# A second seven-product block in the down projections, with weight sums made by adding DMAs

## The chip, the cores and the metric

The kernel runs on one core of a Trainium2 chip. Five engines work side by side: TensorE (PE, with its weight loads shown as PEld), VectorE (DVE), ScalarE (ACT), GpSimd (POOL) and SyncE (SP). Each runs its instructions in the order of the program, and a wait of one instruction holds back all that stand behind it on that engine. The metric is the time of one execution in microseconds (us), as the median of repeated runs.

## The reference

A residual stream of 256 tokens by 2048 features goes through two layers. Each has a mixer (sliding-window attention and a recurrent branch in the first, stick-breaking attention in the second) and an MLP. The change lies in the MLP alone:

```
def squared_relu_mlp(hn, w_up, w_down):
    return jnp.square(jax.nn.relu(hn @ w_up)) @ w_down
...
        h = h + squared_relu_mlp(rms_norm(h, norm_mlp[layer]), w_up[layer], w_down[layer])
```

`w_up` is 2048 by 8192 and `w_down` 8192 by 2048, in float32. All products are to be accurate to about float32.

## The kernel before

**Products.** To keep float32's accuracy, each operand is split in two: `hi`, its rounding to the matmul format fp32r, and `lo`, the rest. A product is hi·hi + hi·lo + lo·hi. ACT writes `hi` (a copy), and DVE `lo` (a subtraction).

**The ring.** SP loads the weights in pieces of 512 KB into the four slots of `raw`, in the order in which they are used. A piece v goes through: load (SP, which waits until the `lo` of piece v-4 is done, `lo_done`), `hi` (ACT, which waits for the load, `raw_in`, and until PE is done with piece v-4, `pe_count`), `lo` (DVE, waits for `hi_done`), and its matmuls (PE, wait for `lo_done`). ACT and DVE work three pieces ahead of PE (`AHEAD`). Up-projection pieces hold 512 rows by 256 columns, down-projection pieces 256 rows by 512 columns.

**The MLP.** It runs in four chunks of 2048 hidden features. A chunk has four quads of the up projection, of 8 pieces each (`up`), and then the down projection from these 2048 inner rows. In the last chunk of each layer this is done in four plain quads (`down`). In the first three it is done in two pairs (`run_pair`), p = 0 and 1, each of 16 pieces over 1024 output columns. There are so 2 layers x 3 chunks x 2 pairs = 12 pairs.

**A pair.** A piece (n, s) is column half n (512 columns) and row block s (256 inner rows). With both token halves (tb = 0 and 1, 128 tokens each) that is a block of two products, one for each token half. A product is six matmuls of 512 columns (`add_product`). Over the first two row blocks and both column halves, the four pieces form a two-by-two block matrix b11, b12, b21, b22 (b21 is column half 0 of row block 1), and the token halves with the same row blocks a two-by-two a11 to a22. The kernel multiplies these with seven products instead of eight (Winograd's form of Strassen's identity), from sums of the inputs (`x_sums_dve`: S1 to S4) and sums of the weights:

- T1 = b12 - b11, T3 = b22 - b12, T2 = b22 - T1 and T4 = T2 - b21, four subtractions of 128 x 1024 elements on DVE (`w_sum_t1`, `w_sum_t3_t2`, `w_sum_t4`). b12 is used again when its slot in `raw` holds another piece, so SP loads a second copy of it (`w_copy_in`).
- T1 takes the place of piece 0 in the ring. T2, T3 and T4 are split beside the ring (`w_sum_split`, into `w_sum_op`) and have their products behind the pieces 5, 7 and 8 (`SUM_AFTER`).

A pair has 31 products. Pieces 0, 1, 4 and 7 have one product each, the others two. Partial sums go from PSUM into the residual `h` on DVE (`pair_add`, 128 x 512), four times within the block, and four times at the ends of the column halves.

**What sets the order.** Nothing is planned at run time: `PAIR` lists the pieces, and `pair_dve`, `pair_act` and `pair_pe` have the places written out. On DVE the last up quad's own work (`hidden`, group 1: `total`, `relu_sq`, `ff_op`) stands between the `lo` of the pair's piece 2 and that of piece 3.

Of the kernel before, what the change touches and what calls it, by code (L numbers as in the profile page):

```python
# [36 lines left out]
P = 128  # L37
# [13 lines left out]
SPLIT_SLOTS = 4  # L51

# [46 lines left out]
def build(nc, x, rel_bias, norm_mix, even_w_in, even_conv_w, even_conv_b, even_gate_a_w, even_gate_a_b,  # L99
# [30 lines left out]
    with ctx:  # L130
# [26 lines left out]
        rstd_tok = rstd_all[:, S:S + TB]  # L157
        ident = sb("ident", [P, P])
# [135 lines left out]
        w_copy_in, w_sums, w_sum_hi, w_sum_lo = sem("w_copy_in"), sem("w_sums"), sem("w_sum_hi"), sem("w_sum_lo")  # L294
# [1099 lines left out]
        SUM_AT = (0, 1, 0)  # L1394

        def after_pair(Q, v):

            return 10 * Q + (v + 1 if v < 9 else 11 if v == 9 else v + 2 if v < 15 else 20)

        def after_pair_half(Q, n, tb):  # L1400

            return 10 * Q + (10 + tb if n == 0 else 17 + 3 * tb)

        def pair_banks(p):

            return 1 + 2 * p, 2 * p, 2 - 2 * p, 3 - 2 * p

        def load_pair(sp, Q, w, row, col, T):

            for v, (n, s) in enumerate(PAIR):  # L1410
                slot = v % RAW_SLOTS
                if v not in (AT_B11, AT_B21):
                    sp.wait_ge(lo_done, 8 * Q + (v + 1 if v + 1 in (AT_B11, AT_B21) else v) - RAW_SLOTS + 1)
                src = w[bass.ds(row + s * 2 * P, 2 * P), bass.ds(col + n * 2 * GC, 2 * GC)].rearrange("(t p) n -> p t n", p=P)
                sp.dma_start(rows_512(raw[:, slot]), src).then_inc(raw_in[slot], 16)
                if v == AT_B11:
                    src = w[bass.ds(row, 2 * P), bass.ds(col + 2 * GC, 2 * GC)].rearrange("(t p) n -> p t n", p=P)
                    if not (isinstance(T, int) and T == 0):
                        sp.wait_ge(w_sum_lo, 3 * T - 1)
                    sp.dma_start(w_sum[:, 1], src).then_inc(w_copy_in, 16)  # L1420

        def x_sums_dve(dve, C, U):
# [4 lines left out]
            s1, s2, s3, s4 = (x_sum[:, i].rearrange("p (t n) -> p t n", t=2) for i in range(4))  # L1427
            dve.tensor_tensor(s1, a21, a22, ALU.add).then_inc(x_sums, 1)
            dve.tensor_tensor(s3, a11, a21, ALU.subtract).then_inc(x_sums, 1)
            dve.wait_ge(x_sums, 4 * C + 1)  # L1430
            dve.tensor_tensor(s2, s1, a11, ALU.subtract).then_inc(x_sums, 1)
            dve.wait_ge(x_sums, 4 * C + 3)
            dve.tensor_tensor(s4, a12, s2, ALU.subtract).then_inc(x_sums, 1)

        def x_sums_split(which, eng, C):

            if which == "act":
                eng.wait_ge(x_sums, 4 * C + 4)
                if not (isinstance(C, int) and C == 0):
                    eng.wait_ge(sum_pe, 6 * C)  # L1440
                eng.activation(x_sum_op[:, :, 0], x_sum[:], ACT.Copy).then_inc(x_sum_hi, 1)
            else:
                eng.wait_ge(x_sum_hi, C + 1)
                eng.tensor_tensor(x_sum_op[:, :, 1], x_sum[:], x_sum_op[:, :, 0].bitcast(F32), ALU.subtract).then_inc(x_sum_lo, 1)

        def w_sum_t1(dve, Q, T):
            dve.wait_ge(raw_in[0], 16 * (2 * Q + 1))
            dve.wait_ge(raw_in[1], 16 * (2 * Q + 1))
            dve.tensor_tensor(w_sum[:, 0], rows_512(raw[:, 0]), rows_512(raw[:, 1]), ALU.subtract).then_inc(w_sums, 1)

# [403 lines left out]
```

## Time and profile before

| | us |
|---|---|
| median of 3 runs | 2083.76 (2083.52 to 2084.83) |
| profiled execution | 2083.83 |
| its span | 2082.1 |
| PE busy | 2071.0 (99%) |
| DVE busy | 1385.3 (67%) |
| ACT busy | 1062.2 (51%) |
| POOL busy | 51.7 (2%) |

A matmul's record is longer than the distance to the next one (390 ns for 128x512 in the pairs), since matmuls are pipelined. What a product costs is read from the starts of successive matmuls. In the same way the record of an instruction on DVE or ACT ends some 0.1 us after the next one has started, where it did not wait. The granted TensorE clock is 1.00 in nearly the whole span (mean 0.999).

### The profile page before, as it was taken

The page shows a single profiled execution, that of the slowest core. Times are in us where ns is not written, and L with a number is a line of the kernel's source. Part 1 is how long each engine was busy: PE and PEld are TensorE (multiplying, and loading weights), DVE is VectorE, ACT ScalarE, POOL GpSimd, SP SyncE. Part 2 cuts the span into 40 slices and gives each one's busy share as a digit, 9 for nine tenths or more (in the row PEclk, how much of TensorE's full clock was granted, in tenths as well). Part 3 has the DMA queues.
Part 4 walks back from the last instruction along what each step waited for, and adds up shares of the span by engine and source line. Part 5 has one row for each costly group of instructions (what it writes and reads, how often), then busy time and mean ns, then how long its engine had stood idle before and what let it go on. Part 6 is the DMA issues. An engine that isn't in the chain of part 4 may idle for free.

```text
span 2082.1 us, 30055 instructions
## 1 busy us (share of the span) xinstructions
PE 2071.0 (99%) x10743; PEld 1756.3 (84%) x10743; DVE 1385.3 (67%) x1757; ACT 1062.2 (51%) x1454; POOL 51.7 (2%) x95
## 2 busy tenths in 40 slices
PE   9999999999999999999999999999999999999998
PEld 8888888888888888888888888888888888888886
DVE  6798566776876686655546666566766776785654
ACT  7589555444544554544444444455544544554454
POOL 3010000000000000000000000000000000000000
PEclk9999999999999999999999999999999999999999
DMA  8544655666666566565665554556666666566654
GB/s 269 177 143 150 205 183 181 223 202 186 197 214 191 190 211 194 183 199 184 189 193 183 162 166 150 185 176 205 200 203 184 207 210 188 190 218 206 197 192 146
DMA packets 299196, 397.40 MB, mean 191 GB/s; under 512 B 12464, under 2 KB 201552, under 8 KB 298960
## 3 DMA queue, kind: packets, MB, share of 16 engines
q1 hardware_dynamic: 297872, 392.01, 60.0%
q0 software_dynamic: 944, 3.70, 0.6%
q8 instruction: 64, 1.05, 0.2%
q14 instruction: 44, 0.36, 0.1%
q10 hardware_dynamic: 272, 0.29, 0.0%
HBM read 393.82 MB, written 2.12 MB: 190 GB/s over the span
## 4 chain that ended last, share of the span: by engine, by line
PE 96%; DVE 1%; ACT 1%; issue 1%; DMA 0%; DVEq 0%; ACTq 0%
PE psum L405 49%; PE psum L1568 7%; PE psum L1570 7%; PE psum L1569 7%; PE psum L451 7%; PE psum L452 7%; PE psum L453 7%; PE psum L426 1%; PE psum L485 1%; PE psum L1113 0%; DVE w_split L1495 0%; DVE w_sum L1456 0%; PE psum L1269 0%; PE psum L1311 0%; ACT w_split L1490 0%
## 5 line engine op out<-in xcount | busy, mean ns | idle before, releaser
L405 PE MATMUL psum<-hg_op,w_split 128*128 128x512 f32 (+1 forms) x5888 | 1035.7, 337 | 0.0
L405 PEld LDWEIGHTS psum<-hg_op,w_split 128*128 128x128 f32 x5888 | 895.6, 188 | 133.6 <-issue 2.9
L384 DVE TENSOR_TENSOR w_split<-raw,w_split 128x1024 fp32r<-128x1024 f32 x518 | 630.8, 1226 | 480.8 <-ACT w_split L377 474.7
L377 ACT ACTIVATE w_split<-raw 128x1024 fp32r<-128x1024 f32 x518 | 544.9, 1058 | 539.6 <-PE psum L405 334.7
L1490 ACT ACTIVATE w_split<-raw 128x1024 fp32r<-128x1024 f32 x180 | 189.2, 1057 | 175.6 <-PE psum L1570 133.5
L1495 DVE TENSOR_TENSOR w_split<-raw,w_split 128x1024 fp32r<-128x1024 f32 x180 | 216.8, 1221 | 87.8 <-ACT w_split L1490 87.8
L1568 PE MATMUL psum<-w_split,ff_op 128*128 128x512 f32 x624 | 243.4, 390 | 0.0
L1570 PE MATMUL psum<-w_split,ff_op 128*128 128x512 f32 x624 | 243.2, 390 | 0.0
L1569 PE MATMUL psum<-w_split,ff_op 128*128 128x512 f32 x624 | 242.9, 389 | 0.0
L451 PE MATMUL psum<-w_split,ff_op 128*128 128x512 f32 x496 | 194.4, 392 | 0.5 <-DVE w_split L384 0.5
L453 PE MATMUL psum<-w_split,ff_op 128*128 128x512 f32 x496 | 193.1, 389 | 0.0
L452 PE MATMUL psum<-w_split,ff_op 128*128 128x512 f32 x496 | 193.0, 389 | 0.0
L1570 PEld LDWEIGHTS psum<-w_split,ff_op 128*128 128x128 f32 x624 | 117.1, 188 | 25.0
L1569 PEld LDWEIGHTS psum<-w_split,ff_op 128*128 128x128 f32 x624 | 117.1, 188 | 24.8
L1568 PEld LDWEIGHTS psum<-w_split,ff_op 128*128 128x128 f32 x624 | 117.1, 188 | 24.8
L451 PEld LDWEIGHTS psum<-w_split,ff_op 128*128 128x128 f32 x496 | 93.2, 188 | 19.6 <-DVE w_split L384 0.9
L453 PEld LDWEIGHTS psum<-w_split,ff_op 128*128 128x128 f32 x496 | 93.1, 188 | 19.5
L452 PEld LDWEIGHTS psum<-w_split,ff_op 128*128 128x128 f32 x496 | 93.2, 188 | 18.8
L466 ACT ACTIVATE cross<-psum 128x256 f32<-128x256 f32 x188 | 66.0, 379 | 56.0 <-PE psum L405 54.4
L550 ACT ACTIVATE ff_op<-relu_sq 128x256 f32 (+1 forms) x128 | 48.5, 418 | 86.0 <-DVE relu_sq L555 85.7
L471 DVE TENSOR_TENSOR total<-psum,cross 128x256 f32<-128x256 f32 x188 | 74.1, 418 | 24.6 <-ACT cross L466 23.9
L1510 DVE SCALAR_TENSOR_TENSOR h<-psum,rstd,h 128x512 f32<-128x512 f32 x96 | 69.6, 744 | 0.7 <-issue 0.3
(200 smaller groups left out, 1411.1 us busy)
## 6 DMA issues: line engine op xcount, KB each, us to landing
raw<-in_w_up_dram SPq DMA_DIRECT2D x256, 512.0 KB, 3.8
raw<-in_w_down_dram SPq DMA_DIRECT2D x256, 512.0 KB, 4.6
raw<-in_odd_w_in_dram SPq DMA_DIRECT2D x96, 512.0 KB, 3.6
raw<-in_even_w_in_dram SPq DMA_DIRECT2D x56, 512.0 KB, 4.5
raw<-in_even_w_out_dram SPq DMA_DIRECT2D x32, 512.0 KB, 3.8
raw<-in_odd_w_out_dram SPq DMA_DIRECT2D x32, 512.0 KB, 3.8
w_sum<-in_w_down_dram SPq DMA_DIRECT2D x12, 512.0 KB, 6.1
early_r<-rel_dram POOLq DMA_DIRECT2D x4, 512.0 KB, 6.2
```

Of the source, the lines that this page charges most:

```text
L377: act.activation(w_hi[:, slot], raw[:, rs], ACT.Copy).then_inc(hi_done, 1)
L384: dve.tensor_tensor(w_lo[:, slot], raw[:, rs], w_hi[:, slot].bitcast(F32), ALU.subtract).then_inc(lo_done, 1)
L405: ins = nc.tensor.matmul(o, l, r, start=(k == 0 and n == 0), stop=(k == KT - 1 and n == 1), skip_group_check=True)
L451: nc.tensor.matmul(acc, xh, hi[:, kt], start=(k == 0), stop=False)
L452: nc.tensor.matmul(acc, xh, lo[:, kt], start=False, stop=False)
L453: ins = nc.tensor.matmul(acc, xl, hi[:, kt], start=False, stop=(k == KT - 1))
L471: dve.tensor_tensor(total[:, i], psum[:, i, 0:S], cross[:, i], ALU.add).then_inc(bank_free, 1)
L1490: eng.activation(rows_512(w_hi[:, slot]), src, ACT.Copy).then_inc(hi_done, 1)
L1495: eng.tensor_tensor(rows_512(w_lo[:, slot]), src, rows_512(w_hi[:, slot]).bitcast(F32), ALU.subtract).then_inc(lo_done, 1)
L1568: nc.tensor.matmul(psum[:, bank], xh[:, kt], hi[:, kt], start=first and kt == 0, stop=False, skip_group_check=True)
L1569: nc.tensor.matmul(psum[:, bank], xh[:, kt], lo[:, kt], start=False, stop=False, skip_group_check=True)
L1570: ins = nc.tensor.matmul(psum[:, bank], xl[:, kt], hi[:, kt], start=False, stop=kt == 1, skip_group_check=True)
```

## The change

The seven-product form is used over row blocks 0 and 1, and again over 2 and 3 (q = 0 and 1), that is over the first 1024 inner rows of each down projection in a pair. A pair has 30 products.

- The signs are turned so that the kinds of weight sums can be made by adding alone: U = b12 + b11 (DVE, in the ring at the places 0 and 2), U + b22 and then (U + b22) + b21, each by a DMA that adds what it reads to what stands in `w_sum` (`accum_op=ALU.add`), and b22 + b12 (DVE, `w_sum_t3`, from a second copy of b12 in `w_sum3`). The products with a turned sign are taken into `h` with `minus_rstd_tok`.
- POOL issues the copies and the adding DMAs (`sums_pool`): per pair two copies, two adds which wait for the `lo` of U, and two adds which wait until the sum before them is split. SP's copy of b12 is gone.
- Per pair there are six splits beside the ring instead of three, with their places in `SUM_SPLIT`, and they share three slots of `w_sum_op`. The sums' products stand behind the pieces 6 (two), 8 (two), 12 and 13.
- The pieces are in another order. Pieces 0, 1, 2, 3, 5, 7, 9 and 11 have one product each, and the others two.
- The input sums are formed in up quads 0 and 1, and split in 1 and 2, which are no longer a loop.

The core of the diff:

```
-        PAIR = [(1, 0), (0, 0), (0, 2), (0, 3), (1, 1), (0, 4), (0, 5), (0, 1), (0, 6), (0, 7)] + [(1, s) for s in range(2, 8)]
-        AT_T1, AT_B11, AT_B22, AT_B21 = 0, 1, 4, 7
-        SUM_AFTER = {5: 0, 7: 1, 8: 2}
+        PAIR = [(1, 0), (0, 0), (1, 2), (0, 2), (1, 4), (1, 1), (1, 5), (1, 3), (1, 6), (0, 1), (1, 7), (0, 3)] + [(0, s) for s in range(4, 8)]
+        AT_U, AT_B11, AT_B22, AT_B21 = (0, 2), (1, 3), (5, 7), (9, 11)
+        LAST_N1, LAST_N0 = 10, 15
+        SUM_AFTER = {6: (0, 1), 8: (2, 3), 12: (4,), 13: (5,)}
+        SUM_SPLIT = {2: (0,), 4: (1,), 5: (2,), 7: (3,), 8: (4,), 9: (5,)}
...
+        def sums_pool(pool, layer, c):
...
+            for p in range(2):
+                T, Q = 2 * ((CHUNKS - 1) * layer + c) + p, Q0 + 8 * c + 4 + 2 * p
+                for q in range(2):
+                    if T:
+                        pool.wait_ge(w_sum_lo, 6 * T - 3 + q)
+                    pool.dma_start(w_sum3[q], piece(wd, D * c, 1024 * p, 1, 2 * q)).then_inc(w_sum3_in[q], 16)
+                for q in range(2):
+                    pool.wait_ge(lo_done, 8 * Q + AT_U[q] + 1)
+                    pool.dma_start(w_sum[:, q], piece(wd, D * c, 1024 * p, 1, 2 * q + 1), accum_op=ALU.add).then_inc(w_add_in[q], 16)
+                for q in range(2):
+                    pool.wait_ge(w_sum_lo, 6 * T + q + 1)
+                    pool.dma_start(w_sum[:, q], piece(wd, D * c, 1024 * p, 0, 2 * q + 1), accum_op=ALU.add).then_inc(w_add_in[q], 16)
...
+        def w_sum_u(dve, Q, q):
...
+            dve.tensor_tensor(w_sum[:, q], rows_512(raw[:, b12]), rows_512(raw[:, b11]), ALU.add).then_inc(w_sums, 1)
+
+        def w_sum_t3(dve, Q, T, q):
...
+            dve.tensor_tensor(w_sum3[q], rows_512(raw[:, v % RAW_SLOTS]), w_sum3[q], ALU.add).then_inc(w_sums3, 1)
...
@@ pair_split, DVE
-                if v == AT_T1:
-                    w_sum_t1(eng, Q, T)
+                if v in AT_U:
+                    w_sum_u(eng, Q, AT_U.index(v))
+                if v in AT_B22:
+                    w_sum_t3(eng, Q, T, AT_B22.index(v))
...
@@ pair_dve
-                if s == 1:
-                    dve.wait_ge(pe_count, after_pair(Q, AT_T1))
-                    pair_add(dve, 1, n1, B, part_added, 1)
-                    w_sum_t3_t2(dve, Q, T)
-                if s == 4:
-                    w_sum_t4(dve, Q, T)
...
+                if s == 1:
+                    dve.wait_ge(pe_count, after_pair(Q, AT_U[1]))
+                    pair_add(dve, 0, n1, B, rstd_tok, part_added, 1)
                 if s == 2:
...
+                    dve.wait_ge(pe_count, after_pair(Q, AT_B11[1]))
+                    pair_add(dve, 0, n0, A, rstd_tok, part_added, 1)
                 if s == 7:
...
+                    pair_add(dve, 0, n1, A, minus_rstd_tok, part_added, 1)
+                if s == 9:
+                    dve.wait_ge(sum_pe, 6 * T + 4)
+                    pair_add(dve, 1, n1, A, minus_rstd_tok, part_added, 1)
+                for j in SUM_SPLIT.get(s, ()):
+                    w_sum_split("dve", dve, T, j)
```

How this moves DVE's instructions is seen at the start of the first pair of a chunk. The names are the engine's tiles: `total`, `relu_sq` and `ff_op` are the up quad's, `w_split` is a piece's `lo`, `w_sum` a weight sum, `w_sum_op` a sum's `lo`, and `h` an addition from PSUM. On DVE before, from the last up quad on:

```order
L1449 TENSOR_TENSOR w_sum<-raw 128x1024
L1495 TENSOR_TENSOR w_split<-w_sum,w_split 128x1024
L1495 TENSOR_TENSOR w_split<-raw,w_split 128x1024 x2
L471 TENSOR_TENSOR total<-psum,cross 128x256 x2
L555 SCALAR_TENSOR_TENSOR relu_sq<-total 128x256 x2
L558 TENSOR_TENSOR ff_op<-relu_sq,ff_op 128x256 x2
L1495 TENSOR_TENSOR w_split<-raw,w_split 128x1024
L1510 SCALAR_TENSOR_TENSOR h<-psum,rstd,h 128x512
L1454 TENSOR_TENSOR w_sum<-raw,w_sum 128x1024
L1456 TENSOR_TENSOR w_sum<-raw,w_sum 128x1024
L1495 TENSOR_TENSOR w_split<-raw,w_split 128x1024 x2
```

The same place on DVE now:

```order
L1472 TENSOR_TENSOR w_sum<-raw 128x1024
L1520 TENSOR_TENSOR w_split<-w_sum,w_split 128x1024
L1520 TENSOR_TENSOR w_split<-raw,w_split 128x1024
L1472 TENSOR_TENSOR w_sum<-raw 128x1024
L1520 TENSOR_TENSOR w_split<-w_sum,w_split 128x1024
L477 TENSOR_TENSOR total<-psum,cross 128x256 x2
L561 SCALAR_TENSOR_TENSOR relu_sq<-total 128x256 x2
L564 TENSOR_TENSOR ff_op<-relu_sq,ff_op 128x256 x2
L1520 TENSOR_TENSOR w_split<-raw,w_split 128x1024 x2
```

A second sum now stands ahead of the `lo` of piece 2, and so ahead of the up quad's last work and of the `lo` of pieces 3 and 4. Behind these, on DVE now:

```order
L1535 SCALAR_TENSOR_TENSOR h<-psum,rstd,h 128x512
L1479 TENSOR_TENSOR relu_sq<-raw,relu_sq 128x1024
L1520 TENSOR_TENSOR w_split<-raw,w_split 128x1024
L1535 SCALAR_TENSOR_TENSOR h<-psum,rstd,h 128x512
L1496 TENSOR_TENSOR w_sum_op<-w_sum,w_sum_op 128x1024
L1520 TENSOR_TENSOR w_split<-raw,w_split 128x1024
L1479 TENSOR_TENSOR early_r<-raw,early_r 128x1024
L1520 TENSOR_TENSOR w_split<-raw,w_split 128x1024
L1496 TENSOR_TENSOR w_sum_op<-w_sum,w_sum_op 128x1024
L1520 TENSOR_TENSOR w_split<-raw,w_split 128x1024
```

The `w_split` rows are the `lo` of the pieces 3 and 4 (the last row of the fence above) and 5, 6, 7 and 8 (here). Between those of 4 and 6 now stand two additions into `h`, a sum of two weights, the `lo` of 5 and the `lo` of a sum.

## Rows read from the trace of the kernel before

**Rows 1.** Page, parts 1 and 4: busy shares, and the chain that ended last.
```profile
PE 2071.0 (99%) x10743; PEld 1756.3 (84%) x10743; DVE 1385.3 (67%) x1757; ACT 1062.2 (51%) x1454; POOL 51.7 (2%) x95
...
PE 96%; DVE 1%; ACT 1%; issue 1%; DMA 0%; DVEq 0%; ACTq 0%
```

**Rows 2.** Windows: length, busy us of each engine, clock, DMA share, GB/s.
```profile
451.00:551.00 100.00, 100.00 (x561) 86.75 (x560) 63.79 (x87) 48.28 (x66) 0.00 (x0) 1.00 0.62 190
551.70:594.30 42.60, 42.38 (x187) 34.63 (x186) 32.72 (x35) 20.63 (x22) 0.00 (x0) 1.00 0.68 220
562.00:572.00 10.00, 10.00 (x45) 8.25 (x44) 10.00 (x11) 5.52 (x7) 0.00 (x0) 1.00 0.73 235
```

**Rows 3.** Timeline of PE, starts of both pairs: start, length, line, idle before.
```profile
551.92 0.40 PE L1568 MATMUL psum<-w_split,x_sum_op 128*128 128x512 f32 x1
...
554.68 0.39 PE L1568 MATMUL psum<-w_split,ff_op 128*128 128x512 f32 x1
...
556.04 0.39 PE L1568 MATMUL psum<-w_split,ff_op 128*128 128x512 f32 x1
...
559.89 0.39 PE L1570 MATMUL psum<-w_split,ff_op 128*128 128x512 f32 x1
560.50 0.50 PE L1568 MATMUL psum<-w_split,x_sum_op 128*128 128x512 f32 x1 [0.22 <-DVE w_split L1495]
...
594.80 0.39 PE L1568 MATMUL psum<-w_split,x_sum_op 128*128 128x512 f32 x1
```

**Rows 4.** Line 1568 of PE: idle before it, us and times, by releaser.
```profile
  DVE w_split L1495: 2.0, 6
```

**Rows 5.** Timeline of DVE, same place, then the second pair.
```profile
545.45 1.22 DVE L1449 TENSOR_TENSOR w_sum<-raw 128x1024 f32<-128x1024 f32 x1
...
549.01 1.22 DVE L1495 TENSOR_TENSOR w_split<-raw,w_split 128x1024 fp32r<-128x1024 f32 x1
...
552.87 0.75 DVE L555 SCALAR_TENSOR_TENSOR relu_sq<-total 128x256 f32<-128x256 f32 x2
...
555.06 1.23 DVE L1495 TENSOR_TENSOR w_split<-raw,w_split 128x1024 fp32r<-128x1024 f32 x1 [0.53 <-ACT w_split L1490]
556.21 0.74 DVE L1510 SCALAR_TENSOR_TENSOR h<-psum,rstd,h 128x512 f32<-128x512 f32 x1
556.87 1.22 DVE L1454 TENSOR_TENSOR w_sum<-raw,w_sum 128x1024 f32<-128x1024 f32 x1
558.00 1.22 DVE L1456 TENSOR_TENSOR w_sum<-raw,w_sum 128x1024 f32<-128x1024 f32 x1
559.13 2.35 DVE L1495 TENSOR_TENSOR w_split<-raw,w_split 128x1024 fp32r<-128x1024 f32 x2
...
593.37 1.23 DVE L1495 TENSOR_TENSOR w_split<-raw,w_split 128x1024 fp32r<-128x1024 f32 x1 [1.49 <-ACT w_split L1490]
```

**Rows 6.** Timeline of ACT over the same two pairs.
```profile
546.77 1.06 ACT L1490 ACTIVATE w_split<-w_sum 128x1024 fp32r<-128x1024 f32 x1 [1.71 <-DVE w_sum L1449]
547.74 1.04 ACT L1490 ACTIVATE w_split<-raw 128x1024 fp32r<-128x1024 f32 x1
...
552.12 0.39 ACT L466 ACTIVATE cross<-psum 128x256 f32<-128x256 f32 x1 [1.01 <-PE psum L405]
553.32 0.75 ACT L550 ACTIVATE ff_op<-relu_sq 128x256 fp32r<-128x256 f32 x2 [0.82 <-DVE relu_sq L555]
553.98 2.94 ACT L1490 ACTIVATE w_split<-raw 128x1024 fp32r<-128x1024 f32 x3
...
596.37 1.06 ACT L1490 ACTIVATE w_split<-raw 128x1024 fp32r<-128x1024 f32 x1 [0.32 <-PE psum L1570]
```

**Rows 7.** Page, part 6: DMA issues, KB of one, us to landing.
```profile
raw<-in_w_down_dram SPq DMA_DIRECT2D x256, 512.0 KB, 4.6
...
w_sum<-in_w_down_dram SPq DMA_DIRECT2D x12, 512.0 KB, 6.1
early_r<-rel_dram POOLq DMA_DIRECT2D x4, 512.0 KB, 6.2
```

More of the change, by code:

```diff
@@ L51 @@
 SPLIT_SLOTS = 4
+SUM_SLOTS = 3
 SWA_FIRST = (13, 23, 33, 45)
@@ L1404, in pair_banks, with piece, load_pair @@
         def pair_banks(p):
-            return 1 + 2 * p, 2 * p, 2 - 2 * p, 3 - 2 * p
-        def load_pair(sp, Q, w, row, col, T):
+            return ((1, 0, 3, 2), (2, 0, 3, 1))[p]
+        def piece(w, row, col, n, s):
+            return w[bass.ds(row + s * 2 * P, 2 * P), bass.ds(col + n * 2 * GC, 2 * GC)].rearrange("(t p) n -> p t n", p=P)
+        def load_pair(sp, Q, w, row, col):
             for v, (n, s) in enumerate(PAIR):
                 slot = v % RAW_SLOTS
[L1412 to L1420, printed above, removed]
@@ L1422, in x_sums_dve @@
-        def x_sums_dve(dve, C, U):
+                sp.wait_ge(lo_done, 8 * Q + v - RAW_SLOTS + 1)
+                sp.dma_start(rows_512(raw[:, slot]), piece(w, row, col, n, s)).then_inc(raw_in[slot], 16)
+        def sums_pool(pool, layer, c):
+            wd, Q0 = w_down[layer], (Q_MLP0, Q_MLP1)[layer]
+            for p in range(2):
[10 more added lines that the diff above has]
+                    pool.dma_start(w_sum[:, q], piece(wd, D * c, 1024 * p, 0, 2 * q + 1), accum_op=ALU.add).then_inc(w_add_in[q], 16)
@@ L1475, in pair_split @@
+                if not (isinstance(T, int) and T == 0 and j < SUM_SLOTS):
+                    eng.wait_ge(sum_pe, 6 * T + j - SUM_SLOTS + 1)
+                eng.activation(w_sum_op[:, slot, 0], src, ACT.Copy).then_inc(w_sum_hi, 1)
+            else:
+                eng.wait_ge(w_sum_hi, 6 * T + j + 1)
+                eng.tensor_tensor(w_sum_op[:, slot, 1], src, w_sum_op[:, slot, 0].bitcast(F32), ALU.subtract).then_inc(w_sum_lo, 1)
         def pair_split(which, eng, Q, T, p, v):
             slot = v % SPLIT_SLOTS
-            src = w_sum[:, 0] if v == AT_T1 else rows_512(raw[:, slot])
+            src = w_sum[:, AT_U.index(v)] if v in AT_U else rows_512(raw[:, slot])
@@ L1604, in pair_pe @@
                             pe.wait_ge(part_added, 4 * T + 4)
-                        ins = add_product(bank, *x(2 * s, tb), *ring(v), v == 2)
-                        if v == 9 or (v == 15 and tb == 0):
+                        ins = add_product(bank, *x(2 * s, tb), *ring(v), v == AT_B11[1] + 1 and half == 0)
+                        if v in (LAST_N1, LAST_N0) and half == 0:
                             ins.then_inc(pe_count, 1)
-                    if v != 9:
-                        ins.then_inc(pe_count, 3 if v == 15 else 1)
@@ L1674, in pair_split_of, with sums_hook, hook @@
                     return lambda which, eng, v: pair_split(which, eng, Q0 + 8 * c + 4 + 2 * p, 2 * (C0 + c) + p, p, v)
[L1676 to L1678 removed]
+                def sums_hook(q):
+                    def hook(which, eng, s):
+                        if s == 1 and which in ("act", "dve"):
+                            x_sums_split(which, eng, C0 + c, q)
+                    return hook
                 up(c, 0, hook, True, sums=True)
[L1681 to L1683 removed]
+                up(c, 1, sums_hook(0), sums=True)
+                up(c, 2, sums_hook(1))
+                up(c, 3, ahead=pair_split_of(0))
                 Q = Q0 + 8 * c + 4
@@ L1690, in mlp @@
             chunk_by_sums(0, both(norm_hook(nrm), turn_hook(nrm, 3, Q0 - 1)))
-            with eng.Fori(1, CHUNKS - 1) as c:
-                chunk_by_sums(c, None)
+            if which == "sp":
+                for c in range(1, CHUNKS - 1):
+                    chunk_by_sums(c, None)
+            else:
+                with eng.Fori(1, CHUNKS - 1) as c:
+                    chunk_by_sums(c, None)
             c = CHUNKS - 1
@@ L1807, in _ @@
             stick_const_pool(pool)
+            for c in range(CHUNKS - 1):
+                sums_pool(pool, 0, c)
             for n in range(NF):
                 stick_pool(pool, n)
+            for c in range(CHUNKS - 1):
+                sums_pool(pool, 1, c)
             gain_pool(pool)
```

192 lines of the change are left out of this document (92 added, 100 removed).

## The prediction

> **What bounds the kernel now.** I read the busy shares and the chain of waits first. PE is busy 99% of the span and holds 96% of the chain [rows 1], so a product that PE is spared is time saved, unless PE then waits for something else. The averages leave room elsewhere, DVE being busy 67%. The view by stretches shows that this room is not where the change works: over a whole pair DVE is busy 32.72 of 42.60 us, but in the 10 us from 562 to 572 it is busy all 10.00, with eleven instructions [rows 2]. Last I read the timelines of PE, DVE and ACT across the start of a pair. There PE already waits: the last matmul ahead of piece 4 starts at 559.89, its successor should at 560.12, and starts at 560.50, released by the `lo` of piece 4 [rows 3]. That is 0.38 us. The view of the line shows six waits for this `lo`, one for each chunk that has pairs [rows 4], some 2.3 us in all (the view puts 2.0 down to it). So at the start of a pair DVE is the bound or nearly so.
>
> **What is removed.** Six matmuls, one product, take from 554.68 to 556.04 [rows 3]: 1.36 us. There are 12 pairs with 31 products each, and 30 after: 12 x 1.36 = 16.3 us less on PE, all on the path.
>
> **What DVE gets.** One piece in the ring or one sum costs DVE 1.13 us where instructions stand behind each other (556.87 to 558.00), and an addition into `h` 0.66 us (556.21 to 556.87) [rows 5]. Before, a pair had 16 `lo`, 4 sums, 3 `lo` of sums and 8 additions: 23 x 1.13 + 8 x 0.66 = 31.3 us. Now it has 16, 4, 6 and 8: 26 x 1.13 + 5.3 = 34.7 us, in a pair of 40.9 us of products. That fits on average. What decides is the order in the first third. PE uses pieces 0 to 3 with one product each, 5.5 us for four pieces, where before two of these had two products.
>
> I follow the first pair of a chunk by the trace's own times. Up to the `lo` of piece 1, which starts at 549.01, nothing changes [rows 5].
> - The second U stands next: 549.01 + 1.13 = 550.14, done at 551.36. ACT starts the `hi` of piece 2 0.10 later (as 546.77 after a sum from 545.45 to 546.67), 551.46 to 552.52. The `lo` starts at 552.55 and is done at 553.78.
> - Now come the up quad's two totals, which ACT can serve by then (it read the last tile at 552.12 before, and does so in 0.39 [rows 6]), 0.34 each: the `relu_sq` start at 553.68 + 0.68 = 554.36. Before, they started at 552.87, and the `lo` of piece 3 at 555.06, 2.19 later, by way of ACT's `ff_op` at 553.32 and the `hi` at 553.98 [rows 5, 6]. Now that `lo` starts at 556.55 and is done at 557.78.
> - PE starts piece 0 at 551.92 and wants piece 3 after three products, at 556.01. PE started 0.15 us after a `lo` was done (559.13 + 1.22 = 560.35, then 560.50 [rows 3, 5]). It gets piece 3 at 557.93: **1.9 us of wait**.
> - On DVE follow the `lo` of 4 (557.69), an addition (558.82), the sum b22 + b12 (559.48), the `lo` of 5 (560.61), an addition (561.74), the `lo` of a sum (562.40) and the `lo` of 6 (563.53, done 564.76). PE wants piece 6 after four products from 557.93, at 563.38, and gets it at 564.91: **1.5 us of wait**.
> - Behind this the pieces have two products each or a sum's product with them, and DVE gains: SUM1's `lo` is done at about 568.5, and PE wants it at 569.0.
>
> The second pair of a chunk has no up quad in its way. PE starts it at 594.80, and is done with piece 0 at 596.16; the `hi` of piece 4, which waits for that, starts at 596.37, 0.21 later [rows 3, 6]. The addition from U waits for three products, 598.88, and starts 0.2 later at 599.1. Then the same chain as above: the `lo` of 6 starts at 599.1 + 0.66 + 1.13 + 1.13 + 0.66 + 1.13 = 603.8, and PE can start at 605.2. It wants piece 6 after seven products, at 604.3: **0.9 us of wait**.
>
> A chunk has 1.9 + 1.5 + 0.9 = 4.3 to 4.4 us of waits, 4.0 more than its 0.38 now. Six chunks: +24.0 us. Below this can fall to some 3.2 a chunk (19 us) if DVE starts 0.4 us earlier at each of the three places, and it rises to 29 us if it starts as much later.
>
> **The adding DMAs.** The trace has none. A plain DMA of this size that POOL issues lands 6.2 us after its issue [rows 7]. POOL has nothing else to do in the MLP. What they may take before they cost anything comes from DVE's order. The second addition to a sum is issued when that sum's `lo` is done, and its own split must have passed ACT when DVE gets to the `lo` of the new sum. Ten instructions of 1.13 and one of 0.66 stand between: 12.0 us, less 1.06 for ACT and 0.2 for the hand-overs: 10.8 us. In the second pair, the first addition of q = 1 has 11.4 us in the same way, from the `lo` of piece 2 (593.37 + 1.23 = 594.6 [rows 5]) to the `lo` of SUM1 (607.2). Bounds: 6.2 us (like the plain one) and 12.4 (it reads two operands, and all of it doubles). I take 9 us, nearer to the row: free.
>
> The Trainium skill ("DMA: Bandwidth & Descriptors", Anatomy of one DMA) gives about 2.0 us plus the bytes at 436 GB/s for a DMA from GpSimd, an estimate of 3.2 us here. By that the additions would be free even if they took three times as long. The row has 6.2 us, and decides.
>
> **The crowd on the DMA engines.** A pair moved 220 GB/s for 42.6 us at a share of 0.68 [rows 2], 17.9 transfers of 524 KB, and 0.68 x 42.6 / 17.9 = 1.62 us for each with all 16 engines. A plain load lands in 4.6 us, SP's copy that stands behind others in 6.1 [rows 7]. Piece 7 is loaded once the `lo` of 3 is done (557.8), and its place on ACT and DVE comes at 564.6, 6.8 us later. With one more transfer in flight it takes 4.6 + 1.6 = 6.2 us and costs nothing, with two it takes 7.8, and 1.0 us is lost, 12 us over 12 pairs. I take +3 us, nearer to the first, as only some of the loads meet two.
>
> **The sum.** 2083.8 (the profiled execution, the same as the median within 0.1) - 16.3 + 24.0 + 3 = 2094.5 us. ACT's three more splits a pair lie beside its own idle time. The input sums of quad 1 (4 x 0.34 and a split of 1.13) fall in a quad in which DVE is busy 64% [rows 2]: nothing. `minus_rstd_tok` and two instructions of POOL per layer: nothing.
>
> **Rivals.**
> - *DMA engines become the bound.* 16 + 2 + 4 transfers at 1.62 are 35.6 us of a pair's 43. If an adding one holds the engines for three times a plain one, it is 30 x 1.62 = 48.6 us, 6.1 more than the present 42.5: +73 us, 2157. At twice it is 42.1, just full, and the loads come late: the upper end of the crowd, about 2105. For it speaks the 0.73 share already reached in this stretch [rows 2]. The Trainium skill ("DMA: Bandwidth & Descriptors", Issuing engines are not separate DMA queues) says that DMAs of all issuing engines run on the same 16, so POOL's would not be extra room. By that rule this rival is open, and no run here shows an adding DMA.
> - *Late additions.* At 12.4 us the split comes 1.0 to 1.6 us late, and ACT and DVE stand behind it. Twelve pairs: +12 to +19 beside the sum, 2106 to 2113.
> - *The gain stays.* DVE's backlog at piece 3 and 6 doesn't build, since the pieces were split further ahead than I reckon: 2083.8 - 16.3 = 2067.5. Against it, `AHEAD` is 3 as before, and DVE already holds up piece 4. It decides if the waits of a chunk stay under 2.4 us: then it is faster.
> - *Even.* Waits of 2.4 to 3.8 us a chunk, as where the up quad's work delays piece 3 by less: about 2084.
>
> **Chances.** Forecast (waits of DVE, additions free or nearly): 0.52. Late additions 0.13, DMA engines full 0.15, even 0.12, gain stays 0.08. A difference of under 0.2% (4.2 us) can't be told from none. Faster 0.08, same 0.14 (with the forecast's own lower edge), slower 0.78. The range for 8 in 10: from 2083, which leaves out the gain and a part of even, to 2130, which leaves out most of the full engines. The forecast's own range is 2088 to 2105.
>
> **What would show it.** PE idle before the matmuls of `add_product`, released by DVE's `w_split`, at piece 3 and 6 in the first pair and at 6 in the second, 4 us a chunk. DVE busy without a gap for some 25 us from there. The landing of the adding DMAs (`w_sum` from `w_down`, POOL) under 10.8 us, and ACT not waiting for them. If ACT waits for `w_sum` from a DMA and PE idles at the sums behind 6, 8 or 12, the late additions are right. If `w_down` loads land in 8 us or more and ACT waits for them, it is the engines. No idle PE at pieces 3 and 6 would make the prediction wrong.

## The result: 1.4% slower, more than forecast

| | before | changed |
|---|---|---|
| median, us | 2083.64 | 2112.1 (2107.9 to 2116.57, 4 runs) |
| profiled execution, us | 2083.83 | 2113.74 |
| its span, us | 2082.1 | 2111.6 |

The ratio is 1.0136, 95% interval 1.0113 to 1.0158. The kernel lost 28.5 us, where +10.7 was forecast. The direction is as forecast, and 2112.1 lies inside the range for 8 in 10 (2083 to 2130), but above the forecast's own (2088 to 2105).

The page of the changed kernel, parts 1, 3 (queues: packets, MB, share of 16 engines), 4 and 6, answers to [rows 1, 7]:

```profile
PE 2066.9 (98%) x10671; PEld 1742.5 (83%) x10671; DVE 1438.3 (68%) x1825; ACT 1096.9 (52%) x1496; POOL 129.5 (6%) x167
...
q0 software_dynamic: 17456, 41.45, 9.1%
...
PE 85%; DVE 5%; DMA 4%; issue 3%; ACT 2%; DVEq 0%; ACTq 0%; SPq 0%
...
raw<-in_w_down_dram SPq DMA_DIRECT2D x256, 512.0 KB, 5.3
...
w_sum<-in_w_down_dram POOLq DMA_DIRECT2D x48, 512.0 KB, 8.9
```

PE has its 72 matmuls less, and still the span is 29.5 us longer. In the chain, DVE has 5% where it had 1, and DMA 4% where it had 0: two causes. The adding DMAs land in 8.9 us, under the 10.8 allowed, and no wait of ACT for one is in the view of waits. But the plain loads beside them land in 5.3 us where they took 4.6. The windows of one pair answer to the pair in [rows 2], where the share was 0.68 (columns as there, the last two are DMA share and GB/s; the share is the time that the packets took, over that of 16 engines, and can so pass 1.00). After:

```profile
557.00:600.00 43.00, 39.54 (x170) 31.49 (x169) 36.29 (x38) 23.00 (x26) 6.33 (x6) 1.00 0.93 273
```

Now PE's waits at the places that the prediction named, one chunk (answers to [rows 3, 4]):

```profile
563.03 0.49 PE L1587 MATMUL psum<-w_split,ff_op 128*128 128x512 f32 x1 [1.70 <-DVE w_split L1520]
...
570.03 0.49 PE L1587 MATMUL psum<-w_split,ff_op 128*128 128x512 f32 x1 [1.20 <-DVE w_split L1520]
...
612.92 0.50 PE L1587 MATMUL psum<-w_split,ff_op 128*128 128x512 f32 x1 [0.52 <-DVE w_split L1520]
```

These are piece 3 and piece 6 of the first pair and piece 6 of the second. What is in brackets is what the record shows as idle. Counted from start to start, less the usual distance of 0.23 us, they are 1.86, 1.37 and 0.69 us. The forecast had 1.9, 1.5 and 0.9. DVE's timeline (answers to [rows 5]) shows the backlog as it was worked out:

```profile
560.39 0.76 DVE L564 TENSOR_TENSOR ff_op<-relu_sq,ff_op 128x256 fp32r<-128x256 f32 x2
561.68 2.36 DVE L1520 TENSOR_TENSOR w_split<-raw,w_split 128x1024 fp32r<-128x1024 f32 x2 [0.53 <-ACT w_split L1513]
563.96 0.74 DVE L1535 SCALAR_TENSOR_TENSOR h<-psum,rstd,h 128x512 f32<-128x512 f32 x1
564.62 1.22 DVE L1479 TENSOR_TENSOR relu_sq<-raw,relu_sq 128x1024 f32<-128x1024 f32 x1
565.75 1.22 DVE L1520 TENSOR_TENSOR w_split<-raw,w_split 128x1024 fp32r<-128x1024 f32 x1
566.89 0.74 DVE L1535 SCALAR_TENSOR_TENSOR h<-psum,rstd,h 128x512 f32<-128x512 f32 x1
567.55 1.22 DVE L1496 TENSOR_TENSOR w_sum_op<-w_sum,w_sum_op 128x1024 fp32r<-128x1024 f32 x1
568.68 1.22 DVE L1520 TENSOR_TENSOR w_split<-raw,w_split 128x1024 fp32r<-128x1024 f32 x1
```

From 561.68 nothing stands idle, and the `lo` of piece 6 (568.68) is the eighth in the queue. What the forecast did not have is in the view of waits (us in total, times, longest):

```profile
ACT w_split L1513 <- DMA raw<-in_w_down_dram: 129.8, 75, 4.9
...
PE psum L1587 <- DVE w_split L1520: 20.7, 18, 1.7
PE psum L1587 <- DVE h L1535: 10.1, 8, 2.3
```

The last row is PE waiting, at the product of a sum, for an addition into `h`. Followed back in the second pair of this chunk, on ACT, DVE and PE:

```profile
620.08 1.06 ACT L1513 ACTIVATE w_split<-raw 128x1024 fp32r<-128x1024 f32 x1 [2.54 <-DMA raw<-in_w_down_dram]
```
```profile
621.17 1.22 DVE L1520 TENSOR_TENSOR w_split<-raw,w_split 128x1024 fp32r<-128x1024 f32 x1 [1.49 <-ACT w_split L1513]
622.31 0.74 DVE L1535 SCALAR_TENSOR_TENSOR h<-psum,minus_rstd,h 128x512 f32<-128x512 f32 x1
```
```profile
623.11 0.50 PE L1587 MATMUL psum<-w_sum_op,x_sum_op 128*128 128x512 f32 x1 [0.30 <-DVE h L1535]
```

The load of piece 10 is late. ACT waits 2.54 us for it, DVE stands 1.49 us in front of its `lo`, and the addition queued behind it frees a bank too late. Over the 12 pairs these waits are 1.59, 1.39, 0.72, 0.46, 0, 0, 0, 0.34, 2.30, 2.43, 0.24 and 2.16 us: 11.6 us.

### The profile page after: what moved, and what is told of

Read it like the earlier page. It is cut to its first block, busy times and chain, and to the rows that moved or that the text cites. A ratio compares the mean times of both kernels' runs of the same rounds, so it can differ in the third digit from the quotient of the medians.

```text
span 2111.6 us, 28948 instructions
## 1 busy us (share of the span) xinstructions
PE 2066.9 (98%) x10671; PEld 1742.5 (83%) x10671; DVE 1438.3 (68%) x1825; ACT 1096.9 (52%) x1496; POOL 129.5 (6%) x167
## 3 DMA queue, kind: packets, MB, share of 16 engines
q0 software_dynamic: 17456, 41.45, 9.1%
## 4 chain that ended last, share of the span: by engine, by line
PE 85%; DVE 5%; DMA 4%; issue 3%; ACT 2%; DVEq 0%; ACTq 0%; SPq 0%
PE psum L411 45%; PE psum L457 7%; PE psum L459 7%; PE psum L458 7%; PE psum L1587 5%; PE psum L1589 5%; PE psum L1588 5%; DMA raw<-in_w_down_dram 4%; DVE w_split L1520 2%; ACT w_split L1513 1%; PE psum L432 1%; DVE h L1535 1%; PE psum L491 1%; DVE w_sum L1472 1%; DVE w_sum_op L1496 1%
## 5 line engine op out<-in xcount | busy, mean ns | idle before, releaser
L390 DVE TENSOR_TENSOR w_split<-raw,w_split 128x1024 fp32r<-128x1024 f32 x518 | 630.9, 1226 | 480.0 <-ACT w_split L383 475.3
L383 ACT ACTIVATE w_split<-raw 128x1024 fp32r<-128x1024 f32 x518 | 544.8, 1058 | 540.3 <-PE psum L411 337.6
L1513 ACT ACTIVATE w_split<-raw 128x1024 fp32r<-128x1024 f32 x168 | 176.7, 1055 | 156.0 <-DMA raw<-in_w_down_dram 129.8
L1520 DVE TENSOR_TENSOR w_split<-raw,w_split 128x1024 fp32r<-128x1024 f32 x168 | 203.7, 1220 | 44.8 <-ACT w_split L1513 44.8
L1587 PE MATMUL psum<-w_split,ff_op 128*128 128x512 f32 x480 | 189.6, 395 | 20.7 <-DVE w_split L1520 20.7
L457 PE MATMUL psum<-w_split,ff_op 128*128 128x512 f32 x496 | 194.4, 392 | 0.4 <-DVE w_split L390 0.4
L459 PE MATMUL psum<-w_split,ff_op 128*128 128x512 f32 x496 | 193.2, 389 | 0.0
L458 PE MATMUL psum<-w_split,ff_op 128*128 128x512 f32 x496 | 193.1, 389 | 0.0
L1589 PE MATMUL psum<-w_split,ff_op 128*128 128x512 f32 x480 | 187.3, 390 | 0.0
L1588 PE MATMUL psum<-w_split,ff_op 128*128 128x512 f32 x480 | 187.2, 390 | 0.0
L1587 PEld LDWEIGHTS psum<-w_split,ff_op 128*128 128x128 f32 x480 | 90.2, 188 | 47.5 <-issue 15.1
L457 PEld LDWEIGHTS psum<-w_split,ff_op 128*128 128x128 f32 x496 | 93.1, 188 | 19.5 <-DVE w_split L390 0.9
L459 PEld LDWEIGHTS psum<-w_split,ff_op 128*128 128x128 f32 x496 | 93.1, 188 | 19.5
L458 PEld LDWEIGHTS psum<-w_split,ff_op 128*128 128x128 f32 x496 | 93.2, 188 | 19.0
L1589 PEld LDWEIGHTS psum<-w_split,ff_op 128*128 128x128 f32 x480 | 90.2, 188 | 19.7
L1588 PEld LDWEIGHTS psum<-w_split,ff_op 128*128 128x128 f32 x480 | 90.3, 188 | 18.7
L556 ACT ACTIVATE ff_op<-relu_sq 128x256 fp32r<-128x256 f32 (+1 forms) x128 | 48.3, 419 | 88.9 <-DVE relu_sq L561 88.9
L1438 POOL DMA_DIRECT2D w_sum<-in_w_down_dram x24 | 29.5, 1227 | 895.7 <-DVE w_split L1520 895.7
```

The costliest lines, as they stand in the source:

```text
L383: act.activation(w_hi[:, slot], raw[:, rs], ACT.Copy).then_inc(hi_done, 1)
L390: dve.tensor_tensor(w_lo[:, slot], raw[:, rs], w_hi[:, slot].bitcast(F32), ALU.subtract).then_inc(lo_done, 1)
L457: nc.tensor.matmul(acc, xh, hi[:, kt], start=(k == 0), stop=False)
L458: nc.tensor.matmul(acc, xh, lo[:, kt], start=False, stop=False)
L459: ins = nc.tensor.matmul(acc, xl, hi[:, kt], start=False, stop=(k == KT - 1))
L1513: eng.activation(rows_512(w_hi[:, slot]), src, ACT.Copy).then_inc(hi_done, 1)
```

## The experiments

All are compared with the kernel before by medians. "Base" below is the changed kernel at 2112.1 us. Where waits of PE are counted from start to start, the distance to the matmul before is taken, less 0.23 us.

**1 and 2. The adding taken out.** e1 leaves `, accum_op=ALU.add` out of both DMAs, e2 leaves out the four DMAs and ACT's wait for them:

```
-                    pool.dma_start(w_sum[:, q], piece(wd, D * c, 1024 * p, 1, 2 * q + 1), accum_op=ALU.add).then_inc(w_add_in[q], 16)
+                    pool.dma_start(w_sum[:, q], piece(wd, D * c, 1024 * p, 1, 2 * q + 1)).then_inc(w_add_in[q], 16)
...
-                    pool.dma_start(w_sum[:, q], piece(wd, D * c, 1024 * p, 0, 2 * q + 1), accum_op=ALU.add).then_inc(w_add_in[q], 16)
+                    pool.dma_start(w_sum[:, q], piece(wd, D * c, 1024 * p, 0, 2 * q + 1)).then_inc(w_add_in[q], 16)
```

> The changed kernel with its four adding DMAs of a pair turned into plain copies of the same bytes, so the sums' products have other weights than the identity asks for. Theory A (crowd): besides the 23.6 us that PE waits at pieces 3 and 6 by DVE's order, it waits some 12 us because loads of raw pieces land late, and they do so because an adding transfer holds the DMA engines for 2.9 us against 1.6 us of a plain one (share of the POOL queue, 9.1% against 0.6%). Then four transfers a pair at 1.6 take 5.3 us of DMA time out of a pair, the loads land earlier, the waits for the addition of the residual behind SUM1 shrink to under 4 us, and the time is 2101 to 2105. Rival B (order alone): that wait comes from where the addition stands on DVE, and would be there with any DMA: 2110 to 2114. Rival C (number of transfers and their place in time, not the adding): 2108 to 2113.

> The changed kernel with its four adding DMAs of a pair left out, and ACT's waits for them with them (the products use the first sum only). Theory A: nothing of the crowd is left but the two plain copies: the wait behind SUM1 is gone, the waits at pieces 3 and 6 stay (1.86, 1.37 and 0.69 us a chunk), 2097 to 2102. Rival B (order on DVE): 2110 to 2114. If the waits at piece 3 and 6 shrink too, then these were not DVE's order but late transfers.

Measured: e1 2097.68 us, ratio 1.0066 (1.0049 to 1.0083); e2 2098.23, 1.0068 (1.0051 to 1.0085). The page and the waits of e1:

```profile
q0 software_dynamic: 11312, 41.45, 6.3%
...
w_sum<-in_w_down_dram POOLq DMA_DIRECT2D x48, 512.0 KB, 6.3
```
```profile
ACT w_split L1513 <- DMA raw<-in_w_down_dram: 95.1, 64, 4.0
PE psum L1587 <- DVE w_split L1520: 20.2, 18, 1.7
```

The 18 waits for `w_split` stay and those for `h` are gone. Four more plain transfers a pair cost nothing that can be told (e1 and e2 are 0.6 us apart); that they add costs 14.4 us. The same 41.45 MB take 9.1% of 2111.6 us of the 16 engines where plain they take 6.3% of 2096.0 us: 192.2 less 132.0, over 48, is 1.25 us more for each adding one. A plain one takes 1.67 us by the same rows (132.0 us for 41.45 MB, 79 times 512 KB), so an adding one takes 2.9 us, 1.75 times as much. This is the time that packets took with other loads in flight.

**3. VectorE's addition moved ahead.** The addition on which PE waits at the product of the third sum is put ahead of the `lo` of piece 10:

```
             for s in range(16):
+                if s == 7:
+                    dve.wait_ge(sum_pe, 6 * T + 2)
+                    dve.wait_ge(part_added, 4 * T + 1)
+                    pair_add(dve, 0, n1, A, minus_rstd_tok, part_added, 1)
                 if s < 16 - AHEAD:
                     pair_split("dve", dve, Q, T, p, s + AHEAD)
```

> The changed kernel with DVE's third addition into the residual (behind SUM1) moved ahead of the lo of piece 10, behind which it stands now. Theory A with the chain as I read it (load of piece 10 late, hi and lo of 10 late, the addition behind it late, SUM2 on PE waits for the addition): this cuts the chain, whatever the loads do; piece 10 itself is needed 7 us later than SUM2. The waits of 11.6 us behind SUM1 go, 2100 to 2103. Rival: PE meets the late load one or two pieces further on, and the gain is under 4 us, 2108 to 2112.

Measured: 2111.31 us, 1.0132 (1.0115 to 1.0149), no better than base. The time is the rival's, but its mechanism is only half of it. In the profiled execution the 11.6 us behind the sums' products are gone, and 5.2 us come back: a late load is met at piece 6 (2.1 us where base has 1.4, in five first pairs, and 1.95 us once in a second) and at the product of the fourth sum (0.5 and 0.6 us). About as much goes to the clock. Behind four of these six waits the granted clock shows half speed for 3.4 us each, where base has one such stretch; matmuls start 0.43 us apart there. One of them (columns as above; the last three are clock, share and GB/s):

```profile
1669.20:1673.20 4.00, 4.00 (x13) 3.13 (x12) 4.00 (x4) 2.55 (x3) 1.20 (x1) 0.57 1.01 231
```

So the addition passed on the lateness of the load, and moving it didn't remove the cause. What the move would be worth at full clock wasn't tried.

**4. The loop in the kernel before.** `up(c, 1)` and `up(c, 2)` written out in place of their loop, as in the changed kernel.

> The kernel before with only its inner loop over up quads 1 and 2 written out (the loop body of a chunk is longer by one quad on PE, ACT and DVE; SP too). Theory: part of the loss (some 5 us) lies at the jump back of the chunk loop, where PE waits 1.5 to 3 us in the changed kernel and not in the one before, since more instructions have to be fetched: 2086 to 2089. Rival: the length of the loop body costs nothing, 2083 to 2084, and the wait at the jump has another cause.

Measured: 2085.16 us, 1.0005 (0.9996 to 1.0015). This edit by itself costs nothing that can be told.

**5 and 6. VectorE's order.** The second U is formed ahead of the `lo` of piece 1, as DVE has time there, and the first sum's split goes one step back. e5 has this with the adding DMAs, e6 with plain ones.

```
-        SUM_SPLIT = {2: (0,), 4: (1,), 5: (2,), 7: (3,), 8: (4,), 9: (5,)}
+        SUM_SPLIT = {3: (0,), 4: (1,), 5: (2,), 7: (3,), 8: (4,), 9: (5,)}
...
-                if v in AT_U:
-                    w_sum_u(eng, Q, AT_U.index(v))
+                if v in (0, 1):
+                    w_sum_u(eng, Q, v)
```

> The changed kernel with two moves on DVE and ACT and all work kept: the second U is formed ahead of the lo of piece 1 (not of piece 2), so that ACT's hi of piece 2 runs beside the lo of piece 1, and the first sum of the block is split behind piece 6 instead of ahead of it. Theory (the waits at pieces 3 and 6 come from DVE's queue): piece 3 comes 1.1 us earlier (its wait of 1.86 goes to 0.7), piece 6 comes 1.13 earlier (1.37 to some 0.3, and 0.69 to 0), and 0.3 to 0.4 us come back where SUM1 waits for its lo: 2.9 less 0.7 us a chunk, 13 us in all. With the crowd as it is: 2096 to 2101. Rival: the waits only move to the next piece, since DVE has as much to do: 2108 to 2113.

> The two moves of e5_order, and the adding DMAs as plain ones (other weights in the sums' products, as in e1_plain). If DVE's order and the adding of the DMAs are two causes that add up, this is 13 us under e1_plain: 2083 to 2087. If they share the wait (a late load hides behind DVE's backlog), it is under 5 us better than e1_plain: 2093 or more.

Measured: e5 2111.77 us, 1.0139 (1.0122 to 1.0156); e6 2083.17, 0.9995 (0.9985 to 1.0004). The waits of PE for `w_split` in e6:

```profile
PE psum L1587 <- DVE w_split L1520: 4.3, 7, 1.3
```

20.2 us of waits fell to 4.3, and the time by 14.5: the order of DVE is a real cost. With adding DMAs the same moves brought nothing, since in e5 PE waited at piece 3 for 0.7 us and at piece 6 for up to 2.7, behind late loads (ACT waited 145.7 us for `raw`). So the two causes do not add up. Adding costs 14.4 us in base's order, and 28.6 (2111.77 less 2083.17) in the order that makes PE wait less.

**7. The chunk loop written out, with plain DMAs (e1 besides).**

```
-                with eng.Fori(1, CHUNKS - 1) as c:
-                    chunk_by_sums(c, None)
+            for c in range(1, CHUNKS - 1):
+                chunk_by_sums(c, None)
```

> e1_plain (adding DMAs as plain ones) with the loop over chunks 1 and 2 written out on every engine. Theory: the 1.5 and 3.3 us that PE stands at the two jumps back come from the loop: 4 to 5 us less, 2092.5 to 2094. Rival: they come from something in the next up quad (the traces put part of it down to DVE's addition before it) and stay, or fetching the longer code costs as much elsewhere: 2097 to 2099.

Measured: 2092.08 us, 1.0036 (1.0021 to 1.005), 5.6 under e1. In base, the jump back is seen on DVE and PE:

```profile
650.06 2.36 DVE L390 TENSOR_TENSOR w_split<-raw,w_split 128x1024 fp32r<-128x1024 f32 x2 [3.73 <-issue]
```
```profile
646.69 0.49 PE L411 MATMUL psum<-hg_op,w_split 128*128 128x512 f32 x1 [1.32 <-DVE h L1535]
```

"issue" is time in which DVE waited for nothing that the trace shows. From the end of one chunk's pairs to the start of the next, the kernel before takes 89.4 us, base 91.0 and 92.7 where a jump lies between, and e7 89.4: the jumps are 4.9 us in the trace of base.

**8. Half the additions.** The second addition of each sum plain, the first adding.

> The changed kernel with the second addition of each sum (b21) as a plain copy, the first (b22) adding as before; so two adding DMAs a pair instead of four, and T4's products with b21 alone. Theory A (time on the DMA engines): four cost 14.4 us, two cost less than half, since the lateness has to get through a slack first: 2100 to 2104. Rival: only one of the two places matters. If it is the first (its transfer lies beside the loads of pieces 4 to 9, which DVE needs at once), this stays at 2110 to 2113; if it is the second, this is 2097 to 2099, like none at all.

Measured: 2101.48 us, 1.0084 (1.0067 to 1.0101), so the first two adding transfers a pair cost 3.8 us, and four 14.4. The second two alone were not tried.

**9, 10 and 11. Towards a faster version.** All three have the chunk loop written out. e9 and e10 have the order of 5. In e9 the second additions are made by DVE (`w_sum_t4` adds the `raw` slot of piece v to `w_sum[:, q]`), and the first ones stay adding DMAs. e10 has four plain DMAs and is the floor. e11 is the kernel before, with both loops written out.

```
+                if v in AT_B21:
+                    w_sum_t4(eng, Q, T, AT_B21.index(v))
```

> Changed kernel with the two moves of VectorE's order (second U ahead of the lo of piece 1, split of SUM1 one step later), the chunk loop written out on all engines, and the second additions (b21, pieces 9 and 11) made by VectorE from the raw slots, ahead of the lo of these pieces, in place of adding DMAs; the first additions (b22) stay adding DMAs. It computes all. My theory (adding transfers crowd the DMA engines and it takes more than two per pair before the loads come late; the rest of the loss is VectorE's order and the loop's jump): the plain floor of the two order moves was 2083.2, less 5.6 for the loop is 2077.6; two adding DMAs per pair cost 0 to 4 us, VectorE's four additions of 1.23 us per chunk lie beside PE work or hold up the lo of pieces 9 and 11 for up to 0.5 us: 2078 to 2086, ratio 0.997 to 1.001. Rival (any adding DMA makes the raw loads late as long as the order is tight, since the order with all four adding stood at 2111.8 where its plain form stood at 2083.2): 2090 to 2098. Rival (VectorE's additions behind the raw load of pieces 9 and 11 hold up PE at each of these pieces by 1 us): 2090 to 2095.

> The same two moves of VectorE's order and the loop written out, with all four transfers into the sum tiles plain (they overwrite and do not add, so the sums are left out of the result). If the three costs (adding, VectorE's order, loop jump) are separate, their removal together gives 2083.2 - 5.6 = 2077.6, range 2076 to 2080, which is about the 16.3 us of fewer products less the longer matmul distance, 2083.8 - 16.3 + 4.6 + about 6 of waits that are left. Rival (the two overlap, a jump's wait was part of the order's): 2081 to 2084.

> The kernel before with its chunk loop and the inner up-quad loop written out on all engines. It tells whether the 5.6 us of the loop jumps belong to the change alone. If the kernel before pays nothing at the jumps (its trace shows no such wait): 2083 to 2085, ratio 1.000. If it pays as the changed kernel does: 2078 to 2080, ratio 0.998; then the loop explains no part of the 28 us.

Measured: e9 2103.49 us, 1.0097 (1.0082 to 1.0113); e10 2077.01, 0.9968 (0.9955 to 0.998); e11 2083.85, 0.9998 (0.9989 to 1.0007). The floor came out where three separate costs put it (2077.6), and writing the loops out gives the kernel before nothing. The jump is a cost of the changed kernel alone. e9 was far off my theory. Its windows, over both first additions (issued at 552.58 and 556.07) and behind them:

```profile
552.60:560.00 7.40, 7.01 (x35) 5.58 (x34) 6.73 (x11) 4.37 (x7) 2.42 (x2) 1.00 0.84 198
560.00:568.00 8.00, 5.86 (x24) 4.17 (x23) 5.33 (x6) 2.91 (x3) 0.00 (x0) 1.00 1.07 323
```

and the same stretch of e10, with plain ones:

```profile
549.10:556.50 7.40, 7.01 (x35) 5.57 (x34) 6.73 (x11) 4.50 (x8) 1.42 (x2) 1.00 0.88 290
556.50:564.50 8.00, 7.92 (x34) 6.18 (x35) 8.00 (x9) 5.88 (x7) 0.72 (x1) 1.00 0.84 274
```

At nearly the same share, 198 GB/s are moved instead of 290. The rest is made up for at a share of 1.07, and the load of piece 6 comes late. ACT and PE of e9:

```profile
566.15 1.06 ACT L1519 ACTIVATE w_split<-raw 128x1024 fp32r<-128x1024 f32 x1 [2.92 <-DMA raw<-in_w_down_dram]
```
```profile
568.52 0.50 PE L1595 MATMUL psum<-w_split,ff_op 128*128 128x512 f32 x1 [2.26 <-DVE w_split L1528]
```

**12 and 13. One adding transfer at a time.** As e9, but half q = 0 has both its additions by DMA, and half q = 1 both by DVE (`w_sum_add`, at pieces 7 and 11). e13 has the DMAs plain.

```
-                for q in range(2):
+                for q in range(1):
                     pool.wait_ge(lo_done, 8 * Q + AT_U[q] + 1)
...
+                if v == AT_B22[1]:
+                    w_sum_add(eng, Q, T, v)
```

> As the kernel before this one (two moves of VectorE's order, loop written out), but the additions are shared out by half of the tile: half 0 is made by adding DMAs for both of its additions (one in flight at a time, some 7 us apart), half 1 by VectorE for both (pieces 7 and 11, from the raw slots, SUM1's split ahead of the lo of piece 7). Two adding transfers per pair as in the last run, but never two at once. It computes all. The last run's trace shows 135 to 234 GB/s at full use of the DMA engines for some 10 us behind the two back-to-back first additions, and its loss sits at piece 6 (2.2 us in a chunk). Theory A (two at once is what makes the raw load late): no wait of over 0.6 us at piece 6, VectorE's four additions leave 0.8 to 1.5 us a pair at SUM3: 2080 to 2090, ratio 0.998 to 1.003. Theory B (a single adding transfer delays the raw loads as well, by the 1.25 us of engine time it takes over a plain one and by its place in the queues): wait at piece 6 of 1 us or more remains: 2090 to 2100.

> The same with the two DMAs per pair plain (they overwrite and do not add, so these additions are left out of the result). Separates VectorE's share from the DMA's: if VectorE's four additions per chunk (4 x 1.14 us of its order, with VectorE busy without a pause for some 25 us of each pair) hold up PE, this stands 3 to 10 us over the 2077.0 of the plain floor; if not, 2076 to 2079. The distance from the adding form is the price of one adding transfer at a time: theory A 0 to 4 us, theory B 8 to 15 us.

Measured: e12 2090.77 us, 1.003 (1.002 to 1.0041); e13 2087.66, 1.0019 (1.0009 to 1.0028). The two additions of a pair lay 15 to 17 us apart, not 7, so one had landed (7.5 us in the median, 9.4 at most) long before the next. Adding then costs 3.1 us. ACT's wait for `raw` and for DVE's sums, of e12:

```profile
ACT w_split L1526 <- DMA raw<-in_w_down_dram: 56.0, 50, 2.7
ACT w_sum_op L1504 <- DVE w_sum L1488: 48.7, 17, 5.0
```

PE waits 0.3 us at piece 6, where theory A allowed 0.6: with as many adding transfers per pair as e9, e12 is 12.7 us faster. Both have two additions a pair on DVE. The spacing is not the only difference, though: the second sum's split now stands ahead of the `lo` of piece 7, and the transfers are other ones of the four. So theory A fits and isn't shown by itself. DVE's additions cost 10.6 us (2087.66 less 2077.01): in the trace of e13 PE waits 0.4 and 0.8 us at the second and third sum of each first pair, and 0.8 at the third of each second. With the same 10.6 us for DVE's share in e9, its adding transfers cost an estimated 15.9 us (2103.49 less 2077.01 less 10.6), where the same two cost 3.8 in e8. In e8 DVE's order leaves waits behind which a late load can hide, and the two are issued a little further apart (4.6 us or more, 3.5 to 5.8 in e9). Which of these counts for how much wasn't separated.

No version of the changed kernel that leaves nothing out beats the kernel before. The best has 2090.8 us. The most that could be won is the 6.8 us of e10.

## Why the prediction fell short

- *12 products less, -16.3 us.* Right. The floor shows it: 2083.8 - 16.3, with 4.9 us more of waits in its pairs (7.0 from start to start, less the 2.1 of before) and 5.4 us by longer distances, counted as below, is 2077.8. Its profiled execution took 2078.2, and 2077.01 is the median.
- *Waits by DVE's order, +26.3 and 24.0 net.* Right: 23.7 us in six chunks (1.86 at piece 3, 1.7 in the first chunk of a layer; 1.37 to 1.40 at piece 6, once 1.85; 0.69 in the second pair), less the 2.1 that were there before, is 21.6 net. e6 removed most of them by order alone.
- *Adding DMAs land in 9 us of 10.8 allowed: free.* They landed in 8.9 us, and ACT doesn't wait for them. That they are free to wait for was worked out; that 9 came so close was luck, as it was chosen between bounds of 6.2 and 12.4.
- *The crowd on the DMA engines, +3 us.* This is the step that failed. It took an adding transfer for a plain one of 1.62 us, and asked only how many a load meets. More plain ones cost nothing (e1, e2), but an adding one has 2.9 us of engine time. By the forecast's own count a pair then needs 18 x 1.62 + 4 x 2.9 = 40.8 us of its 43, nearly the "just full" of the rival that it gave 0.15 for and put at 2105. The measured share is 0.93. The term is 14.4 us by e1, and the trace of base has nearly all of it: 11.6 us at the sums' products, and 1.7 us behind one wait of 2.3 us, where the granted clock shows half speed for 3.4 us, of which 2.3 lie in this row (0.71 in the mean):

```profile
1677.00:1681.00 4.00, 3.69 (x11) 2.96 (x12) 3.03 (x4) 2.00 (x2) 0.75 (x1) 0.71 1.07 405
```

- *What no term held.* The jump back of the chunk loop, 5.6 us by e7, and the distance between matmuls. Over the pairs, with the waits and the stretch at half speed left out, this is 0.2293 us from start to start in base and 0.2278 before, over 2160 matmuls 3.3 us. Besides, single matmuls start 0.33 us after the one before, mostly the second one behind a wait: 34 in base and 6 before, 2.8 us. The first part is in e1 and e10 too (0.2293 and 0.2296); its cause was not tried.

The account of the span: -16.4 (products) - 2.1 (waits that were there) + 23.7 + 11.6 + 1.7 + 6.1 (distances) + 4.9 (jumps, as read in the trace) = 29.5, and 29.5 us lie between the profiled spans.

*The rivals.* Full engines was half right: the engines are not the bound over a pair (0.93), but full for 20 us of it (1.01 from 557 to 577). Late additions did not come. The Trainium skill ("DMA: Bandwidth & Descriptors", Issuing engines are not separate DMA queues) holds that all issuing engines share the 16. The traces agree: beside POOL's adding transfers SP's loads landed in 5.3 us instead of 4.6. Beside as many plain ones (e1) they landed in 4.7.

*Open.* Why the jump costs the changed kernel 5.6 us and the kernel before nothing: in the trace of e4, whose loop body is longer in the same way, DVE goes on 0.17 us after its last addition. The queues give a hint. In the 12 us around the jump (640 to 652) base moves instructions, in blocks of 16 KB and 8 KB:

```profile
q8 instruction: 2, 0.03, 1.0%
q14 instruction: 2, 0.02, 0.3%
```

The second block of 16 KB is moved from 648.27 to 649.25, inside DVE's 3.73 us, and DVE goes on at 650.06. The kernel before (635 to 647) and e7 (634 to 646) move none there. But e4 moves two of 16 KB around its jump too (630 to 642, none on q14) and pays next to nothing, so that DVE waited for its instructions is likely and not shown. Open is also whether four adding transfers, each started only when the one before has landed, would reach the floor; this needs other places for the sums' products, and wasn't tried.

## What to carry to other kernels

Price a DMA by the time it holds the shared engines, not only by its own landing: one that nobody waits for can still make late the loads that everybody waits for. Look at the share of the stretch in which it flies, with all that fly there. Adding transfers started one after the other were cheap here (3.1 us for two a pair). Where two causes hold up the same engine at the same places, taking one away shows less than its worth, and sometimes nothing: the new order gave 14.5 us without the adding, and nothing with it.

## What the runs showed of the hardware

- A DMA of 512 KB that adds into SBUF landed in 8.9 us (6.3 plain in e1, 5.6 in e10), took about 2.9 us of the 16 engines (1.67 plain), and 1.20 to 1.23 us of POOL to issue (0.72 plain). 48 of them made 6144 more packets on the queue than 48 plain ones (17456 against 11312), 128 each.
- Two of them issued 3.5 us apart (e9) went with a share of 0.84 of the 16 engines while 198 GB/s were moved; plain ones with 0.88 and 290 GB/s (e10).
- In base a wait of PE of 2.3 us (at 1677) was followed by 3.4 us at 1.2 GHz, and one of 2.4 us (at 1723) by none. In e3 four of six waits of 1.95 to 2.1 us were. What tells them apart wasn't tried.
